# One-column activations placed between ScalarE's functions in mixer, norms and router

### What is the reference?

```python
h = rms_norm(x, lw['norm1_g']) * (1 + sc1) + sh1
mix, ... = mix_layer(h, pos, lw, conv_buf, gla_s, ret_s, past)
x = x + g1 * mix
h = rms_norm(x, lw['norm2_g']) * (1 + sc2) + sh2
x = x + g2 * ffn(h)          # layer 0: swiglu(h); layer 1: moe(h)

# in mix_layer
u = c_a * sigmoid(c_g)
out_a = silu(layer_norm(causal_dwconv(u, ...)))
q = rms_norm(heads(f_q)); k = rms_norm(heads(f_k))
logf = log_sigmoid(f_f + fox_fb)
o_b = softmax attention with a log-forget bias
glog = log_sigmoid(g_lr @ gla_w_gate2 + gla_b_gate) / GLA_TAU
out_c = rms_norm(gla_chunked(...)) * silu(g_o)
out_d = rms_norm(retention_chunked(...)) * silu(r_g)
mix = concatenate([out_a, out_b, out_c, out_d]) @ w_out

# the router, in moe
vals, idx = top_k(h @ router, 2)
gates = softmax(vals)
```

### Which lines change?

`table_for(function)` runs the given function on one column (a scratch column of `SM`) and waits until it is done. It is called at eight places of each layer's stream. The diff, cut to its calls and a line around each:

```diff
+            def table_for(function):
+
+                chain(A(small(245), EPSB, function))
...
                     act.wait_ge(stored, 16 * nstored[0])
+                table_for(ACT.Sqrt)
                 if l:
                     for c in range(KC):
                         act.wait_ge(x_ready, c + 1)
...
                 A(cg, cg, ACT.Sigmoid).then_inc(ev["glu_gate"], 1)
+                table_for(ACT.Exp)
                 for tt in range(2):
                     b = job(l, f'tkv{tt}')
...
                 A(GA, GA, ACT.Ln, bias=1.0).then_inc(ev["gla_ln"], 1)
+                table_for(ACT.Exp)
...
                 A(GKD, GKD, ACT.Exp, scale=1.0 / 16.0).then_inc(ev["gla_kexp"], 1)
+                table_for(ACT.Silu)
                 act.wait_ge(ev["conv_taps"], l + 1)
...
                     A(z, z, ACT.Silu).then_inc(ev["gate_silu"], 1)
+                table_for(ACT.Sqrt)
                 read(A(R[:, :], job(l, 'var')[:, 0:T], ACT.Sqrt, bias=EPSB, scale=1.0 / GW))
...
                     read(A(RNG[:, c, :], job(l, f'gn{c}')[:, 0:T], ACT.Sqrt, bias=EPSB, scale=1.0 / HD))
+                table_for(ACT.Silu)
...
                 A(CAT[:, 0:2, :], CAT[:, 0:2, :], ACT.Silu).then_inc(ev["gate_silu"], 1)
+                table_for(ACT.Sqrt)
                 act.wait_ge(ev["gla_cat"], l + 1)
...
                 read(A(R[:, :], job(l, 'rms2')[:, 0:T], ACT.Sqrt, bias=EPSB, scale=1.0 / DM))
+                table_for(ACT.Exp if l % 2 else ACT.Silu)
```

### Where does the old version spend its time?

One profiled execution on the slowest core, in us unless ns is written; L12 is line 12 of the kernel. 1 busy time (PEld: TensorE's weight loads), 2 busy tenths in 40 slices (PEclk: granted clock), 3 DMA queues, 4 the chain that ended last, 5 costly groups with the idle time before them and its releaser, 6 DMA issues.

```text
span 1944.7 us, 27519 instructions
## 1 busy us (share of the span) xinstructions
PE 1814.1 (93%) x9770; PEld 1440.6 (74%) x9770; DVE 1470.0 (76%) x1742; ACT 1037.4 (53%) x1393; POOL 228.0 (12%) x191
## 2 busy tenths in 40 slices
PE   5899798899998997977999999999999999999998
PEld 2687354799986873556788888888888888888886
DVE  0599385355565993755898989989889898898997
ACT  1221334143322213321778778777777787787875
POOL 2027900000002279100000000000000000000000
PEclk6897797899999976977899999999999999999998
DMA  9574798355418747922699999999999999999993
GB/s 360 209 275 168 261 418 282 130 174 174 152 33 293 282 162 259 413 106 87 250 364 337 364 366 339 366 333 365 373 334 365 358 342 369 339 362 365 337 370 122
DMA packets 238518, 552.21 MB, mean 284 GB/s; under 512 B 14793, under 2 KB 43633, under 8 KB 234097
## 3 DMA queue, kind: packets, MB, share of 16 engines
q1 hardware_dynamic: 224736, 475.96, 68.1%
q0 software_dynamic: 5920, 70.23, 9.1%
q10 hardware_dynamic: 7792, 5.08, 0.8%
HBM read 546.16 MB, written 5.08 MB: 283 GB/s over the span
## 4 chain that ended last, share of the span: by engine, by line
PE 86%; DVE 6%; DMA 4%; issue 2%; ACT 2%; SPq 0%; DVEq 0%; ACTq 0%
PE bank L800 19%; PE bank L801 19%; PE bank L802 19%; PE bank L762 11%; PE bank L1110 3%; PE bank L767 3%; DMA ring_low<-w_ada 2%; PE bank L818 2%; DMA ring_high<-w_ada 1%; PE bank L841 1%; PE bank L929 1%; PE bank L927 1%; PE bank L739 1%; DVE ring_high L1885 1%; PE bank L746 1%
## 5 line engine op out<-in xcount | busy, mean ns | idle before, releaser
L1690 DVE TENSOR_TENSOR WL<-ring_low,WH 128x1024 fp32r<-128x1024 f32 (+1 forms) x705 | 853.7, 1269 | 132.4 <-ACT WH L1383 81.9
L1591 ACT ACTIVATE WH<-ring_low 128x1024 fp32r<-128x1024 f32 x672 | 676.2, 1062 | 80.1 <-PE bank L802 78.5
L800 PE MATMUL bank<-WH,HGH 128*128 128x512 f32 x896 | 354.4, 396 | 4.3 <-DVE WL L1690 4.3
L802 PE MATMUL bank<-WH,HGL 128*128 128x512 f32 x896 | 349.9, 391 | 0.0
L801 PE MATMUL bank<-WL,HGH 128*128 128x512 f32 x896 | 349.7, 390 | 0.0
L800 PEld LDWEIGHTS bank<-WH,HGH 128*128 128x128 f32 x896 | 168.8, 188 | 37.3 <-DVE WL L1690 4.6
L802 PEld LDWEIGHTS bank<-WH,HGL 128*128 128x128 f32 x896 | 168.7, 188 | 35.7
L801 PEld LDWEIGHTS bank<-WL,HGH 128*128 128x128 f32 x896 | 169.0, 189 | 32.8
L800 PE MATMUL bank<-WH,ATH 128*128 128x512 f32 x448 | 175.8, 393 | 0.0
L802 PE MATMUL bank<-WH,ATL 128*128 128x512 f32 x448 | 174.5, 390 | 0.0
L801 PE MATMUL bank<-WL,ATH 128*128 128x512 f32 x448 | 174.4, 389 | 0.0
(11 more groups left out here) (381 smaller groups left out, 2644.3 us busy)
## 6 DMA issues: line engine op xcount, KB each, us to landing
ring_low<-moe_w SPq DMA_DIRECT2D x336, 1024.0 KB, 7.3
ring_low<-ffn_w SPq DMA_DIRECT2D x33, 1024.0 KB, 5.3
ring_low<-w_ada SPq DMA_DIRECT2D x16, 2048.0 KB, 20.0
ring_high<-w_ada SPq DMA_DIRECT2D x8, 2048.0 KB, 20.4
ring_low<-w_in SPq DMA_DIRECT2D x7, 2048.0 KB, 17.5
ring_low<-w_out SPq DMA_DIRECT2D x4, 2048.0 KB, 14.6
ring_high<-w_in SPq DMA_DIRECT2D x3, 2048.0 KB, 12.1
C<-consts SPq DMA_DIRECT2D x1, 1170.0 KB, 20.0
```

Of the source, the lines that this page charges most:

```text
L800: mm(out, sh, mh, start=start, stop=False)
L802: return mm(out, sl, mh, start=False, stop=stop)
L1591: A(WH2[:, n % (2 * NSPLIT), :], eraw[q % NRAW][:, n % 2 * HALF:(n % 2 + 1) * HALF], ACT.Copy).then_inc(high_ready, 1)
L1690: return tt_(out, full, high.bitcast(F32), ALU.subtract)
```

### How long did it take before?

| | |
|---|---|
| median of 3 runs | 1944.89 us (1934.96 to 1949.08) |
| the profiled execution | 1946.58 us, span 1944.7 us |
| mean granted TensorE clock | 0.933 |
| TensorE busy | 1814.1 us, 93% of the span |
| VectorE busy | 1470.0 us, 76% |
| ScalarE busy | 1037.4 us, 53%, 1393 instructions |
| chain that ended last | PE 86%, DVE 6%, DMA 4%, issue 2%, ACT 2% |

### What was expected?

TensorE was taken to bound most of the span, with only serial mixer and norm hand-overs able to shorten. 6.4 us gained less 2.2 us lost gave 4.2 us less: 1944.9 - 4.2 = 1940.7 us, range 1931 to 1949.

### What happened to the run time?

The kernel needs nearly the same time, 0.19% more.

| | before | after |
|---|---|---|
| median, 20 runs each | 1945.88 us | 1949.91 us |
| lowest to highest | 1934.96 to 1950.7 us | 1944.94 to 1954.74 us |
| profiled execution, its span | 1946.58, 1944.7 us | 1948.7, 1946.9 us |
| mean granted clock | 0.933 | 0.936 |

The ratio is 1.0019 with a 95% interval of 1.001 to 1.0028: the change makes the kernel about 3.7 us slower (0.0019 x 1945.88), and not 4.2 us faster.

What follows compares the result with a forecast made beforehand.

Steps and rivals of the forecast that it cites:

- Five table loads: Before the first norm's root and decode exponential, both layers, and layer 0's retention-norm root: moved into idle time, 6.4 us gained.
- two places: PSUM bank drain after the sigmoid (0.6 us) and key copies in gated linear attention (about 0.5 us), each layer: 2.2 us lost.
- the drain after the sigmoid: Load and one-column activation push a PSUM bank's drain from 109.42 to about 110.9 us: 0.6 us lost in each layer.
- the loads counted as free: Other loads, the router's and dense feed-forward's among them, stand off the chain; nothing was counted for them.
- the Silu ahead of the score copies: Before gated linear attention's intra-chunk copies: 1.5 us against 0.99 us of slack makes key copies about 0.5 us late, each layer.
- the strongest way to a slower kernel: ScalarE's copies fall behind at all eight places, 16 x 0.2 = 3.2 us, adaLN weight waits swallow gains: about 1948 us.

### Why was the prediction wrong?

**What was forecast.** Five table loads of 1.28 us on the path would go (6.4 us), two places would give back 2.2 us, and the time would be 1940.7 us. Measured: 1949.91 us against 1945.88, ratio 1.0019 (1.001 to 1.0028), slower.

**Main cause of the outcome.** Each call puts a table load and a one-column activation into ScalarE's stream and waits for it. These cost more where ScalarE is late (5.8 and 4.9 us, in two kernels that hold only those) than they bring where the load stood on the chain (5.8 us). About half of the cost is the wait that each of them carries, and without it the change isn't measurably slower. With all eight calls but without their waits the kernel took 1944.66 us, ratio 0.9994 (0.998 to 1.0007); with the waits 1.0019. The one wait that was tried by itself is that after the sigmoid, and it costs no less than all together (1.003 to 0.9992, or 7.4 us, against 4.9; the intervals cover the difference). There ScalarE's queue used to issue the stores of k and v ahead, while the engine was loading tables. Waiting for the activation put the issues (1.59 and 0.46 us in layer 0) between two copies and the drain of a PSUM bank for which TensorE was waiting. That call alone, two one-column activations in the whole kernel, took it to 1952.81 us, ratio 1.003 (1.0016 to 1.0043); the same call without its wait to 1946.78 us, 0.9992 (0.9979 to 1.0004). That the wait costs is shown by these runs. That it costs by way of the stores is read from the traces: in both kernels with this wait they are issued behind it, and in the six others ahead. The wait with the stores moved out of its way wasn't tried.

**The gain was right in sum.** The prediction took 6.4 us from five loads on TensorE's and VectorE's path. With just the three calls in each layer that remove them, the kernel took 1942.1 us, ratio 0.997 (0.9956 to 0.9985): 5.8 us less (0.0030 x 1948). Two of the five were over-counted. Before the retention norm of layer 0 the second root then waited for TensorE, and 0.83 us of 1.28 was won. Before the first norm of layer 1, the sum of squares that the root reads ended almost together with the load. With the load gone, the root waited 0.80 us for TensorE, which leaves 0.48 (timeline of the changed kernel):

```profile
588.54 0.48 ACT L1398 ACTIVATE R<-bank,SM 128x264 f32<-128x264 f32 x1 [0.80 <-PE bank L746]
```

Nor did the exponential's load leave the chain in both layers. In layer 1 of the trace with just these three calls it stands there again at its new place after the logarithm (731.37 us), with copies for adaLN behind it. That trace ends only 3.5 us ahead of the one before, so that the 5.8 us rest on the timed runs, and their split over the five places isn't shown.

**The step that failed first: the drain after the sigmoid.** The prediction put the load and the activation, 1.5 us, on the drain and got a pause of TensorE of 0.6 us per layer: "its end to 111.3, while TensorE wants that bank at about 110.7". Without the wait the pauses are 0.69 and 0.68 us, so the arithmetic was right for what it looked at. With the wait they are 2.42 and 1.16 us: it left out that the change waits for the activation, and that two DMA issues stand next in ScalarE's stream. In the trace of before, those issues lie at 106.62 and 107.04 us, ahead of copies that come earlier in the program; that was the sign that the queue runs ahead, and that a wait ends it.

The Trainium skill ("Advanced Engine Details and Errata", Sequencer and Instruction Queues) says that the sequencer reads an instruction, pushes it into a queue if it is one for the engine, where it waits for its semaphore, and that further engine instructions can be read and queued while a control instruction executes. The traces agree that the sequencer is ahead of the engine. The store of k is issued when four engine instructions are left ahead of it, at the start of the logarithm before the change (106.62 us) and at the start of the sigmoid where the call has no wait (109.93 us); behind a wait it is issued at 112.00 us, when the activation is done.

**A pause of TensorE is not its price.** From the drain before the call to the drain of the next tile, the changed kernel lost 4.2 us in layer 0 (1.47 us behind at the sigmoid, 119.95 - 114.29 = 5.66 us behind at the drain) and 1.4 us in layer 1 (2.15 to 3.57 us), 5.6 us in all against pauses of 3.6 us. Where the clock stayed up, the next tile's drain came 0.26 to 0.28 us later than the pause alone explains (2.51 us for a pause of 2.23, 1.42 for 1.16, 0.95 for 0.69, in four kernels). In layer 0 of the changed kernel the granted clock fell from 1.00 to 0.50 (2.4 to 1.2 GHz) after the pause (stretches of the changed kernel; the clock is the third figure from the end):

```profile
112.00:114.60 2.60, 0.18 (x2) 0.02 (x1) 2.60 (x1) 1.12 (x4) 0.00 (x0) 0.93 1.05 350
114.60:117.00 2.40, 2.40 (x6) 1.89 (x7) 2.37 (x2) 0.21 (x1) 0.00 (x0) 0.50 1.03 280
```

That isn't the same in every run: with the call after the sigmoid alone, the pause was 2.23 us and the clock stayed at 1.00. The prediction priced the pause alone.

A loss can also be made up. In layer 1 the changed kernel was 3.57 us behind at that drain and 2.09 us behind at 704.72 us of before. From 679 to 712 us the mean granted clock was 0.74, against 0.69 before. The kernel with the call after the sigmoid alone shows the same (4.38 to 2.90 us, 0.74), and that with all calls but no waits too (1.43 us, 0.74); with the sigmoid's call without its wait the clock was 0.69 and nothing came back. So the loss of layer 1 was gone some 50 us later in three of four traces, while that of layer 0 was all there at 168.60 us of before (5.65 us behind).

**The second step that failed: the loads counted as free.** The prediction gave 0.5 us per layer for the Silu ahead of the score copies and nothing for the other loads off the chain. Those four calls alone took the kernel to 1953.79 us, ratio 1.0025 (1.0011 to 1.0039): 4.9 us. The 0.5 us was the 1.5 us of load and activation less 0.99 us that ScalarE had been idle before the key copies. But it had been idle waiting for TensorE, and TensorE itself waited for the late score copies: 2.22 us in place of 0.85 in layer 0 of that kernel. The slack moved along with the delay. At the key copies the four kernels with the call lose 0.9 to 1.5 us in layer 0 and 1.2 to 2.9 in layer 1, 2.1 to 3.9 in all, where 1.0 was forecast. Another 1.8 to 2.5 us goes in layer 0 where TensorE runs at half clock for longer (about 10 us in place of 3.4 with those four calls alone). It shows in the four traces with the calls and in none of the four without, but in that kernel 2.4 us were made up again before layer 1. Which of these losses make the 4.9 us isn't shown.

**The parts add up.** Three calls 0.997, the one after the sigmoid 1.003, the other four 1.0025: together 1.0025, each give or take 0.0014, measured 1.0019 (1.001 to 1.0028). What the forecast called the strongest way to a slower kernel, ScalarE behind at all eight places and 16 x 0.2 us on the chain, gave 1948 us. Measured were 1949.91 us, but that is luck: the one-column activations take 3.2 us in sum, while 5.8 us went at one place of the stream, and the gains were not swallowed.

**What stays open.** The changed kernel's profiled run began late: TensorE's first matmul, which waits for the first adaLN weights, started at 14.36 us in place of 10.48. The six kernels of the experiments have 10.51 to 14.52 us, and the one at 10.51 (the other four calls) was the slowest, so the late start doesn't explain the time. What sets it wasn't tested. Of the 5.8 us after the sigmoid, about 2.4 us (5.8 - 3.4) are not pause, and 3.3 us (5.8 - 2.51) are not placed if only the loss of layer 0 counts: the waits for adaLN weights and GpSimd's gathers downstream shift by several us from one trace to the next.

### What carries over to other kernels?

Loading an activation table early paid where the load of the next function stood on the chain and what came behind its new place could bear the delay: three such calls per layer brought 5.8 us, eight brought a loss of 3.7. Idle time in front of an instruction is slack only if what it waits for isn't delayed as well. Before adding an instruction to a stream, read what comes next in it, DMA issues included, and don't wait for a result that nobody reads: the same load cost 0.3% of the kernel with its wait and nothing measurable without. Price a new pause of the bottleneck engine by the hand-overs that follow, not by its own length: it can grow by a drop of the clock, and it can be made up.

### What did the runs show of the hardware?

- A DMA issue in ScalarE's queue overtook four engine instructions ahead of it in the program (load, sigmoid and two copies before the change). The wait for the one-column activation held it back from 106.62 to 112.00 us, in a run that was 1.47 us behind there.
- Issuing the same store took 1.59 and 1.39 us in layer 0 in the two traces with the wait after the sigmoid, and 0.34 us in layer 1 of both; with the issue ahead of the wait it took 0.38 us in layer 0. What makes it long wasn't tested.
- The exponential and the logarithm that follow each other in the first log-sigmoid of a layer draw a load of 1283 ns each, in both layers and in every kernel here. The Trainium skill ("ScalarE: Activation LUTs", Table sets: the hidden batching unit) names a set that holds both and one load for the pair. In these kernels the measurement decides: two loads of 1283 ns, with nothing but the exponential between them.
